# A hybrid encoder layer: projections of the next tile and LN2 of the last one, issued in alternation

## What was changed

q and og are no longer issued inside the generator: it yields the list of their 16 units. LN2 likewise yields three functions: statistics, one chunk, the store. The loop at the end issues the statistics, then for each of the eight chunks the chunk and two units, then the store. Per tile it is the same set of instructions. The first tile's units, and the last tile's LN2, have no partner and are issued alone.

```diff
-            for u_ in fm_units(2, ev_q, MM) + fm_units(5, ev_og, MM):
-                u_()
-            yield
+            yield fm_units(2, ev_q, MM) + fm_units(5, ev_og, MM)
...
             def normalize(gname, bname, rs, RS, nm, NM, bf_out):
                 for dj in range(KC):
+                    normalize_chunk(dj, gname, bname, rs, RS, nm, NM, bf_out)
+
+            def normalize_chunk(dj, gname, bname, rs, RS, nm, NM, bf_out):
+                if True:
                     fw.op("dve", [R[dj], RS], [R[dj]], ...)
                     fw.op("pool", [R[dj], NM], [R[dj]], ...)
...
-            rs, RS, nm, NM = ln_finalize(mb, MB, eb, EB)
-            normalize("ln2g", "ln2b", rs, RS, nm, NM, False)
-            out_toks.append(fw.dma("pool", s_o, R, [], ...))
+            st2 = {}
+
+            def ln2_fin():
+                st2["v"] = ln_finalize(mb, MB, eb, EB)
+
+            def ln2_chunk(dj):
+                rs, RS, nm, NM = st2["v"]
+                normalize_chunk(dj, "ln2g", "ln2b", rs, RS, nm, NM, False)
+
+            def ln2_out():
+                out_toks.append(fw.dma("pool", s_o, R, [], ...))
+            yield (ln2_fin, ln2_chunk, ln2_out)
...
-        next(gens[0])
+        for u_ in next(gens[0]):
+            u_()
...
-            if t_ + 1 < NT:
-                next(gens[t_ + 1])
-            try:
-                next(g_t)
-            except StopIteration:
-                pass
+            units = list(next(gens[t_ + 1])) if t_ + 1 < NT else []
+            fin, chunk, outd = next(g_t)
+            fin()
+            per = (len(units) + KC - 1) // KC if units else 0
+            for dj in range(KC):
+                chunk(dj)
+                for u_ in units[dj * per:(dj + 1) * per]:
+                    u_()
+            outd()
```

More of the change, by code:

```diff
@@ L790, in tile_gen @@
             yield
-            rs, RS, nm, NM = ln_finalize(mb, MB, eb, EB)
-            normalize("ln2g", "ln2b", rs, RS, nm, NM, False)
-            out_toks.append(fw.dma("pool", s_o, R, [], lambda e: e.dma_start(out=outTv[:, :, tsl], in_=resid[:])))
+            st2 = {}
[5 more added lines that the diff above has]
+            def ln2_out():
+                out_toks.append(fw.dma("pool", s_o, R, [], lambda e: e.dma_start(out=outTv[:, :, tsl], in_=resid[:])))
+            yield (ln2_fin, ln2_chunk, ln2_out)
         gens = [tile_gen(t_) for t_ in range(NT)]
```

## The program it belongs to

```python
h = x @ w_in[l]
u, v, q, f_pre, i_in, og, g_a, g_b = jnp.split(h, splits, axis=-1)
y_a = sgu_mixer(jax.nn.gelu(u), jax.nn.gelu(v), ...)
y_b = hgrn2_mixer(q, f_pre, i_in, og, ...)      # uses silu(q), silu(og)
merged = (jax.nn.sigmoid(g_a) * (y_a @ w_branch[l, 0])
          + jax.nn.sigmoid(g_b) * (y_b @ w_branch[l, 1]))
x = layer_norm(ALPHA * x + merged @ w_out[l], ln1_g[l], ln1_b[l])
ffn = conv_ffn(x, ffn_w_up[l], ffn_conv_w[l], ffn_conv_b[l], ffn_w_down[l])
ple = jax.nn.sigmoid(x @ ple_w_gate[l]) * (p[l] @ ple_w_proj[l])
x = layer_norm(ALPHA * x + ffn + ple, ln2_g[l], ln2_b[l])
```

## The kernel as it stood

| | |
|---|---|
| median of 3 runs | 4069.09 us (4064.09 to 4148.9) |
| profiled execution | 4091.05 us |
| its span on the slowest core (core 5) | 4089.5 us |
| spans of the 8 cores | 4041.2 to 4089.5 us |
| granted TensorE clock, core 5 | 0.839 of full speed |
| busy: PE / DVE / ACT / POOL | 2829.3 / 1552.7 / 1684.6 / 495.4 us |

### Profiler output for the unedited kernel

The page is one execution under the profiler, slowest core; times in us unless marked ns, Lnnn a source line. Parts: engine busy times, 40 slices in busy tenths (PEclk is TensorE's granted clock), DMA queues, the critical chain, the costliest instruction groups (busy, mean ns, idle before and its releaser), DMA issues.

```text
span 4089.5 us, 44834 instructions; the slowest of 8 cores (4041.2 to 4089.5 us)
## 1 busy us (share of the span) xinstructions
PE 2829.3 (69%) x14144; PEld 1355.6 (33%) x14144; DVE 1552.7 (38%) x2408; ACT 1684.6 (41%) x2547; POOL 495.4 (12%) x794
## 2 busy tenths in 40 slices
PE   4446554456788577956788577956789577956796
PEld 2222221124333333323333333323333333323332
DVE  0243221035442454335442454335441454335442
ACT  1341321055343635356343634356343634346342
POOL 2011211110102001110101001110111001110102
PEclk9667777788899789978899788988999789987777
DMA  9557465541333323341333223341333323331231
GB/s 172 92 103 145 107 130 90 97 119 62 114 119 118 90 99 108 114 121 63 113 120 123 85 94 108 119 121 61 115 119 120 89 93 106 122 111 57 98 119 67
DMA packets 205192, 431.60 MB, mean 106 GB/s; under 512 B 34336, under 2 KB 116256, under 8 KB 204832
## 3 DMA queue, kind: packets, MB, share of 16 engines
q1 hardware_dynamic: 90144, 341.43, 24.6%
q0 software_dynamic: 114816, 87.30, 13.4%
HBM read 423.17 MB, written 59.24 MB: 118 GB/s over the span
## 4 chain that ended last, share of the span: by engine, by line
PE 46%; ACT 18%; DVE 14%; issue 11%; DMA 8%; POOL 2%; DVEq 1%; ACTq 0%; POOLq 0%; SPq 0%
PE pmm L346 36%; PE pmm L415 5%; DMA sb_wsl<-w_in 3%; DVE sb_sh L602 3%; ACT sb_t L754 3%; DVE sb_t L756 3%; DVE sb_t L758 3%; ACT sb_gs L750 2%; DMA sb_wsl<-w_dn 2%; DMA sb_wsl<-w_up 2%; POOL sb_resid L707 2%; PE pax L346 1%; ACT sb_xbf L709 1%; ACT sb_ft L534 1%; DVE sb_ft L528 1%
## 5 line engine op out<-in xcount | busy, mean ns | idle before, releaser
L346 PE MATMUL pmm<-sb_xbf,sb_wsl 128*128 128x512 bf16 x5888 | 1478.5, 411 | 342.2 <-ACT sb_xbf L709 134.7
L346 PEld LDWEIGHTS pmm<-sb_xbf,sb_wsl 128*128 128x128 bf16 x5888 | 602.4, 104 | 1168.8 <-issue 659.7
L346 PE MATMUL pmm<-sb_arena,sb_wsl 128*128 128x512 bf16 x1920 | 491.3, 414 | 145.8 <-DMA sb_wsl<-w_dn 107.2
L346 PEld LDWEIGHTS pmm<-sb_arena,sb_wsl 128*128 128x128 bf16 x1920 | 200.8, 105 | 418.9 <-issue 251.1
L707 POOL TENSOR_TENSOR sb_resid<-sb_resid,sb_t 128x512 f32<-128x512 f32 x128 | 205.2, 1636 | 867.8 <-DVE sb_resid L706 867.8
L695 ACT ACTIVATE sb_tbf<-sb_resid 128x512 bf16<-128x512 f32 x128 | 80.6, 630 | 545.9 <-DVE sb_resid L729 351.3
L415 PE MATMUL pmm<-sb_wsl,sb_xbf 128*128 128x256 bf16 x2048 | 253.1, 288 | 50.9 <-DMA sb_wsl<-w_in 50.9
L783 DVE TENSOR_TENSOR sb_t<-pmm,sb_tbf 128x512 f32<-128x512 f32 x64 | 44.3, 692 | 548.0 <-ACT sb_tbf L781 322.3
L637 PE MATMUL pax<-sb_tbf,sb_ones 128*128 128x512 bf16 x64 | 35.4, 553 | 297.9 <-ACT sb_tbf L633 297.9
L415 PEld LDWEIGHTS pmm<-sb_wsl,sb_xbf 128*128 128x128 bf16 x2048 | 210.0, 103 | 88.4 <-issue 54.7
L760 ACT ACTIVATE sb_t<-sb_t 128x512 f32<-128x512 f32 x176 | 110.8, 629 | 305.7 <-DVE sb_t L758 305.6
(11 more groups left out here) (135 smaller groups left out, 3498.5 us busy)
## 6 DMA issues: line engine op xcount, KB each, us to landing
sb_wsl<-scr_win SPq DMA_DIRECT2D x224, 512.0 KB, 3.3
sb_wsl<-scr_wug SPq DMA_DIRECT2D x77, 512.0 KB, 3.5
sb_wsl<-scr_wuv SPq DMA_DIRECT2D x77, 512.0 KB, 3.3
sb_wsl<-scr_wdn SPq DMA_DIRECT2D x56, 704.0 KB, 4.6
sb_wsl<-w_in POOLq DMA_DIRECT2D x32, 512.0 KB, 21.0
scr_win<-sb_wsl SPq DMA_DIRECT2D x32, 512.0 KB, 7.6
sb_resid<-xT POOLq DMA_DIRECT2D x8, 2048.0 KB, 11.0
outT<-sb_resid POOLq DMA_DIRECT2D x8, 2048.0 KB, 8.8
```

The costliest lines, as they stand in the source:

```text
L346: last = e.matmul(out, lhsT=slot[:, k, j * 128:(j + 1) * 128], rhs=rhs3[:, k, :], start=(k == 0), stop=(k == nk - 1))
```

## Measured

The kernel now needs 2.9% less time.

| | before | after |
|---|---|---|
| median of 10 runs each, same chip | 4069.07 us | 3952.69 us |
| ratio of the runs | | 0.9712, 95% interval 0.9701 to 0.9723 |
| profiled execution, and its span on the slowest core | 4091.05 and 4089.5 us | 3949.48 and 3947.9 us |
| spans of the 8 cores | 4041.2 to 4089.5 us | 3911.0 to 3947.9 us |
| granted TensorE clock, slowest core | 0.839 | 0.858 |

A forecast was written before the change was run, and what follows sets the result against it. TensorE was taken to bound the kernel, waiting at tile boundaries. Saving 19 us there, less the front's give-back, nets about 14 us at each of seven boundaries, 98 us: 4069 becomes 3970 us, range 3925 to 4020.

The forecast's parts named there:

- the transposes would come 13 us after og instead of 32.2: At each tile boundary, only the head's matmuls, sigmoids and an unchanged 8 us remain after og: 19 us saved.
- TensorE's share of the old 32.2 us: Between og's last matmul and the next transposes, TensorE waits 6.01 and 16.21 us, with 6.52 us of matmuls between.
- the give-back at the front: At q's start, LN2 statistics and chunk 0 delay evictions: a 2 to 4 us stall, 2 to 3 us half-clock matmuls.
- The first eviction: ScalarE empties q's first bank after LN2 statistics and chunk 0, estimated 11 us; four banks give TensorE about 7.5 us.
- The way to slower: In-order ScalarE makes q and og pairs wait for LN2 chunks: 60 us, about 4140 us total; chance of slower 0.04.

## Afterwards

### Why the prediction was right

The cause of the gain: before, the old tile's LN2 stood in ScalarE's queue, and behind that in VectorE's, between og's last eviction and the sigmoids and scans of the next tile's first heads: the statistics, then eight chunks at 1.68 us each. From og's last matmul to the first transpose this took 32.2 us, in which TensorE had some 10 us of work. The change puts LN2 under the 30 us of q and og matmuls, and 13.6 us are left. From q's first matmul to the first transpose a boundary takes 44.9 us instead of 61.9; 17.0 us at seven boundaries is 119 us, and the kernel went from 4069.07 to 3952.69 us, 116 less.

Point by point:

- That the transposes would come 13 us after og instead of 32.2 was right: 13.6 us in the trace after. The way that was summed up is the one that is left: the head's matmuls at full pace (3.62 us), the last sigmoids, and the 8.05 us from their end to the first transpose, unchanged. The prediction told TensorE's share of the old 32.2 us from one boundary (6.0 us of wait for the statistics' bank, 6.52 us of slow matmuls, 16.2 us of wait at the transposes), and these are not three gains that add up: in the kernel before the first wait was 0, 2.26 or 6.0 us, by boundary, and the whole hardly moved (32.2 to 32.5 us). ScalarE's chunks set it, and these came at 1.68 us each because each waited for GpSimd's add; ScalarE's eight instructions alone take 5.73 us.
- The term that was mis-sized is the give-back at the front: a stall of 2 to 4 us and 2 to 3 us of slow matmuls were forecast, together some 5 us. Measured: a stall of 1.06 us at the boundary read, and q and og 31.2 us long instead of 29.7 (means of the seven boundaries), 1.5 us given back. The first eviction came about when it was expected (TensorE went on 10.3 us after q's first matmul, where 11 were estimated), but the first four units, at the low clock with which q begins anyway, took 9.3 us instead of the 7.5 us at full pace, so the banks filled up only just before. Nor did the short stop lower the pace: the matmuls behind it (94 recorded) took 20.88 us, 0.22 us each. So 17 us were won at a boundary, not 14, and the time came out 17 us under the 3970 us forecast.
- The way to slower, that the in-order ScalarE would double q and og, did not happen: it kept pace with its chunk and two evictions inside each 3.5 us of matmuls. The danger is real, though. With all eight chunks put ahead of q and og, TensorE stood 12.33 us on its four full banks, and of the 2.9% only 0.6% was left (4040.86 us).

What the runs settle about the cause: with the statistics alone ahead of q and og and the chunks issued behind them, the kernel took 3970.52 us, since VectorE and GpSimd then work ahead anyway and only 5.73 us of ScalarE stay before the sigmoids. With the order of before, but ScalarE's part and the store moved into the next tile's first heads, it took 41 to 51 us less than before: the transposes came 23.8 us after og, held by VectorE, whose eight multiplies ended 17.1 us after og and stood before the scans. With the statistics and VectorE's and GpSimd's part put ahead of q and og as well, without any alternation, it took 3940.19 us. So the alternation is not what gains; it is one way of keeping LN2's work out of both places where TensorE waits for it. Nor is it the earlier store: with all of LN2 ahead, the store went out some 30 us earlier than before and the kernel gained 0.6%, and with ScalarE's part and the store later the kernel was faster.

Two links stay readings of the traces. That VectorE's multiplies come next after ScalarE's part is read from the scans' start; no run moved them alone. And the higher clock of the head's matmuls (3.62 us instead of 6.52) was not tried by itself: it could gain nothing while LN2's chunks stood there, and now that these matmuls are on the way to the transposes, the low clock would cost some 2.9 us there (an estimate from the two durations).

### What to carry to other kernels

Where engines work through their queues in order, look at what stands in each queue between the last result of one stage and the first input of the next, and move it under a stage that another engine bounds. TensorE's waits at the boundary do not tell what to move: they shifted from one place to another while the sum stayed. Count both ends: work moved ahead delays the evictions there, and the number of free PSUM banks times the time of a unit, at the clock that TensorE has at that point, says how much delay is free. A helper that spans three engines need not be moved as one piece; here ScalarE's place counted first and VectorE's next, and once the statistics were ahead, VectorE's and GpSimd's part ran ahead by itself.

### What the runs showed of the hardware

- A store issued by GpSimd is a member of its queue like any other: where it waits for its data, a 0.31 us copy behind it is late. With ScalarE's part and the store moved behind the first transposes, this cost about 6 us a tile.
- VectorE and GpSimd slow each other. VectorE's multiply of two SBUF tiles took 0.68 us alone and 1.75 us (median) while GpSimd's adds ran beside it, and the adds 1.26 us alone and 1.71 us (median) beside the multiplies, so that LN2's chunks went at 1.68 us each; two scans took up to 4.42 us beside these adds and 2.34 us without. The Trainium skill, "SBUF — State Buffer", section "Who interferes with whom", has a VectorE instruction with two SBUF inputs contend with a GpSimd instruction that reads SBUF, through a shared pair of ports under an exclusive lock. The durations agree that the two contend. A multiply and an add one after the other would be 1.94 us by their times alone, more than the 1.68 us, so no run here shows that either keeps the other out for its whole length.
- A stop of 1.06 us did not lower TensorE's granted clock (1.00, which is 2.4 GHz, in the 10 us behind it), while q's first matmuls, a short time behind a wait of 3.79 us, ran at a granted 0.81 (10 us from 1266, a mean over both levels). In the kernel before, behind a wait of 6.01 us, the head's 16 matmuls took 6.52 us at a granted 0.51, about the lower level, 1.2 GHz. The windows of the kernel after, core 2, then one of the kernel before, core 5 (busy times and counts by engine, then PEclk, DMA share, GB/s):

```profile
1266.00:1276.00 10.00, 8.89 (x32) 3.51 (x32) 6.95 (x7) 5.83 (x8) 4.90 (x4) 0.81 0.22 58
1276.00:1286.00 10.00, 9.95 (x48) 4.47 (x46) 5.61 (x4) 6.63 (x11) 7.96 (x6) 1.00 0.39 128
```

```profile
1318.00:1324.00 6.00, 6.00 (x15) 2.03 (x15) 6.00 (x6) 2.09 (x3) 5.49 (x4) 0.51 0.00 0
```
